# Pooling matmuls of the last two tiles in other PSUM banks, and a narrower wait ahead of the first attention units

**Trace summary.** One profiled execution on the slowest core, in us unless ns is written; L12 is line 12 of the kernel. 1 busy time (PEld: TensorE's weight loads), 2 busy tenths in 40 slices (PEclk: granted clock), 3 DMA queues, 4 the chain that ended last, 5 costly groups with the idle time before them and its releaser, 6 DMA issues.

```text
span 1034.7 us, 17157 instructions; the slowest of 8 cores (1030.1 to 1034.7 us)
## 1 busy us (share of the span) xinstructions
PE 959.0 (93%) x5624; PEld 473.0 (46%) x5624; DVE 430.6 (42%) x903; ACT 386.4 (37%) x729; POOL 211.1 (20%) x284
## 2 busy tenths in 40 slices
PE   2799799999988988899998999999999999999998
PEld 0355344444445775444443444444444444444443
DVE  4366465666663654555777312121331212121111
ACT  3366566666656884236675111112100211111000
POOL 1255243333332002432533120000000000010000
PEclk9899899999998999999999999999999999999999
DMA  8988243322217899600332083442188244449371
GB/s 219 250 197 177 84 95 72 71 57 67 75 29 191 185 251 260 134 1 2 45 53 41 1 134 53 73 82 41 47 135 166 52 82 75 68 68 146 65 150 61
DMA packets 68357, 104.82 MB, mean 101 GB/s; under 512 B 28464, under 2 KB 39472, under 8 KB 66096
## 3 DMA queue, kind: packets, MB, share of 16 engines
q0 software_dynamic: 28672, 50.99, 32.0%
q1 hardware_dynamic: 39168, 52.59, 16.4%
q10 hardware_dynamic: 432, 0.16, 0.1%
HBM read 142.13 MB, written 12.58 MB: 150 GB/s over the span
## 4 chain that ended last, share of the span: by engine, by line
PE 79%; DMA 6%; DVE 6%; issue 5%; ACT 4%; ACTq 0%; DVEq 0%; SPq 0%; POOLq 0%
PE psall L728 15%; PE psall L705 15%; PE psall L695 14%; PE psall L391 12%; PE psall L536 5%; DMA arena<-xt 3%; PE psall L600 3%; PE psall L484 2%; PE psall L547 2%; PE psall L502 2%; PE psall L506 2%; DVE arena L1099 2%; DMA v_scr<-arena 2%; PE psall L564 1%; PE psall L413 1%
## 5 line engine op out<-in xcount | busy, mean ns | idle before, releaser
L391 PE MATMUL psall<-arena 128*128 128x512 bf16 x1032 | 243.0, 387 | 22.6 <-DVE arena L1099 18.1
L705 PE MATMUL psall<-arena 128*128 128x512 bf16 x704 | 166.3, 379 | 1.9 <-DVE arena L1251 1.9
L695 PE MATMUL psall<-arena 128*128 128x512 bf16 x704 | 166.3, 379 | 0.0
L391 PEld LDWEIGHTS psall<-arena 128*128 128x128 bf16 x1032 | 98.2, 99 | 140.0 <-issue 40.5
L1313 DVE TENSOR_TENSOR arena<-arena,psall 128x512 bf16<-128x512 f32 x88 | 60.5, 688 | 242.8 <-PE psall L705 239.7
L728 PE MATMUL psall<-arena 128*128 128x512 bf16 x704 | 152.3, 379 | 2.2 <-DVE arena L1313 2.2
L1005 ACT ACTIVATE arena<-psall 128x512 f32<-128x512 f32 x88 | 52.5, 597 | 254.1 <-PE psall L695 254.0
L728 PEld LDWEIGHTS psall<-arena 128*128 128x128 bf16 x704 | 68.8, 98 | 85.7 <-issue 3.2
L705 PEld LDWEIGHTS psall<-arena 128*128 128x128 bf16 x704 | 68.8, 98 | 85.2 <-issue 2.3
L695 PEld LDWEIGHTS psall<-arena 128*128 128x128 bf16 x704 | 68.9, 98 | 83.1
L1099 DVE SCALAR_TENSOR_TENSOR arena<-psall,arena 128x128 bf16<-128x128 f32 x320 | 87.1, 344 | 29.8 <-ACT arena L801 29.5
(11 more groups left out here) (117 smaller groups left out, 906.5 us busy)
## 6 DMA issues: line engine op xcount, KB each, us to landing
arena<-w_gu_t POOLq DMA_DIRECT2D x22, 1024.0 KB, 9.2
arena<-w_in_t SPq DMA_DIRECT2D x12, 1024.0 KB, 14.1
arena<-w_d_t POOLq DMA_DIRECT2D x8, 1408.0 KB, 15.9
arena<-xn SPq DMA_DIRECT2D x16, 512.0 KB, 3.7
arena<-xr SPq DMA_DIRECT2D x4, 2048.0 KB, 18.0
outT<-arena SPq DMA_DIRECT2D x32, 256.0 KB, 3.7
arena<-xt POOLq DMA_DIRECT2D x4, 1024.0 KB, 21.6
v_scr<-arena SPq DMA_DIRECT2D x32, 128.0 KB, 3.7
```

The lines of the kernel that those rows point to most:

```text
L391: ins = pe.matmul(psb[bank], lhsT=xs(T, kc), rhs=wch[c][:, kc * 512:(kc + 1) * 512], start=kc == 0, stop=kc == 7)
L695: ins = pe.matmul(psb[2 + (2 * n) % 4], lhsT=w[:, kc * 512 + fl * 128: kc * 512 + fl * 128 + 128], rhs=hnh[:, kc * 1024 + t2 * 512: kc * 1 ...
L705: ins = pe.matmul(psb[3 + (2 * n) % 4], lhsT=w[:, kc * 512 + 256 + fl * 128: kc * 512 + 256 + fl * 128 + 128], rhs=hnh[:, kc * 1024 + t2 * ...
```

**Starting point.**

| what | value |
| --- | --- |
| measured time, median of 3 runs | 1038.39 us (1037.96 to 1039.62) |
| the profiled execution's own time | 1036.3 us |
| span of the traced core in it (cores: 1030.1 to 1034.7) | 1034.7 us |
| granted TensorE clock, mean of each core | 0.987 to 0.99 |
| TensorE busy | 959.0 us, 93% |
| VectorE busy | 430.6 us, 42% |
| ScalarE busy | 386.4 us, 37% |
| GpSimd busy | 211.1 us, 20% |
| TensorE's share of the chain that ended last | 79% |

**Task.**

```python
def parallel_mixer(xn, cos, sin, w_in, q_norm_g, k_norm_g, pool_w, pool_scale, w_out):
    proj = xn @ w_in                                   # 1024 -> 3072
    q, k, v, u = jnp.split(proj, [1536, 2048, 2560], axis=-1)
    q = rope_partial(rms_norm(q, q_norm_g), cos, sin) * (HEAD_DIM ** -0.5)
    k = rope_partial(rms_norm(k, k_norm_g), cos, sin)
    # three dilated branches per head, merged by their softmax denominators
    attn = dilated_attention(q, k, v)
    pooled = pool_mixer(u, pool_w, pool_scale)
    return jnp.concatenate([attn, pooled], axis=-1) @ w_out

def pool_mixer(u, pool_w, pool_scale):
    # per channel group: trailing mean over 2, 4, 8, 16 positions minus the token,
    # then a 128x128 map of the group, then a scale per channel
    ...

def layer(h):
    h = h + parallel_mixer(rms_norm(h), ...)
    h = h + memory_cross_attention(rms_norm(h), rms_norm(mem), ...)
    return h + swiglu_ffn(rms_norm(h), w_gate_up, w_down)
```

**Patch.** Tiles 30 and 31 do both pooling products in banks 4 and 5 instead of bank 7. Conv of tile 30 no longer waits for the last copy of tile 29 but for the norm of the last k unit to have read bank 4; conv of tile 31 waits for the transposed q of tile 31 to have left bank 5. Attention unit 0 waits for all but the last two u evictions, unit 1 for all of them as before. The PV product of unit 0, the first to write bank 4, waits for the last pooling copy of tile 30.

```diff
--- before.py
+++ after.py
@@ -110,6 +110,11 @@
 def x_place(T):
 
     return 4096 * ((T // 4 + 2) % 3) + 1024 * (T % 4) if T < 16 else 2048 * ((T // 2 - 8) % 3) + 1024 * (T % 2)
+
+
+def pool_bank(T):
+
+    return {30: 4, 31: 5}.get(T, 7)
 
 
 def last_reader_of_x(T):
@@ -421,17 +426,22 @@
                 pe.wait_ge(s_ust, UU[(T, "u")])
                 if first:
                     pe.wait_ge(s_s0, 16)
+                elif T < 30:
+                    pe.wait_ge(s_pooled, T - 16)
+                elif T == 30:
+                    pe.wait_ge(s_qs, len(QK))
                 else:
-                    pe.wait_ge(s_pooled, T - 16)
+                    turned_wait(pe, PAIR[(31, ("q0", "q1"))] - 1)
+                bank = psb[pool_bank(T)]
                 un, up = ust[T % 3], ust[(T - 1) % 3]
                 for g in range(4):
                     b0 = (512 if first else 0) + g * 128
-                    pe.matmul(psb[7][:, g * 128:(g + 1) * 128], lhsT=un[:, g * 128:(g + 1) * 128], rhs=Bm[:, b0:b0 + 128],
+                    pe.matmul(bank[:, g * 128:(g + 1) * 128], lhsT=un[:, g * 128:(g + 1) * 128], rhs=Bm[:, b0:b0 + 128],
                               start=True, stop=False)
-                    ins = pe.matmul(ap2(psb[7], 0, 128, g * 128, [[8, 16]]), lhsT=up[:, g * 128:(g + 1) * 128],
+                    ins = pe.matmul(ap2(bank, 0, 128, g * 128, [[8, 16]]), lhsT=up[:, g * 128:(g + 1) * 128],
                                     rhs=Bedge[:, g * 16:(g + 1) * 16], start=False, stop=not first)
                     if first:
-                        ins = pe.matmul(ap2(psb[7], 0, 128, g * 128, [[8, 16]]), lhsT=un[:, g * 128:(g + 1) * 128],
+                        ins = pe.matmul(ap2(bank, 0, 128, g * 128, [[8, 16]]), lhsT=un[:, g * 128:(g + 1) * 128],
                                         rhs=Bedge[:, 64 + g * 16:64 + (g + 1) * 16], start=False, stop=True)
                 ins.then_inc(s_conv, 1)
 
@@ -440,7 +450,7 @@
                     pe.wait_ge(s_poolw, 1)
                 pe.wait_ge(s_dst, T - 15)
                 for g in range(4):
-                    ins = pe.matmul(psb[7][:, g * 128:(g + 1) * 128], lhsT=poolw[:, g * 128:(g + 1) * 128],
+                    ins = pe.matmul(psb[pool_bank(T)][:, g * 128:(g + 1) * 128], lhsT=poolw[:, g * 128:(g + 1) * 128],
                                     rhs=dst[T % 2][:, g * 128:(g + 1) * 128], start=True, stop=True)
                 ins.then_inc(s_pmm, 1)
 
@@ -478,7 +488,7 @@
                     pe.wait_ge(s_trA, 32)
                     pe.wait_ge(s_trD, 48)
                 if u <= 1:
-                    pe.wait_ge(s_ust, len(UU))
+                    pe.wait_ge(s_ust, len(UU) - 2 + 2 * u)
                 for (pc, n, kst, qmv, _, _) in s_items(h, r4, g):
                     b = b0 + pc // 512
                     ins = pe.matmul(psb[b][:, pc % 512: pc % 512 + n], lhsT=kst, rhs=qmv, start=True, stop=True)
@@ -494,8 +504,8 @@
                     pe.wait_ge({2: l_v16, 1: l_v4, 0: l_v1}[g][h % 2], 16 * (h // 2 + 1))
                 if g == 2 and c >= 2:
                     pe.wait_ge(s_fin, c - 1)
-                if u == 3:
-                    pe.wait_ge(s_pooled, 16)
+                if u in (0, 3):
+                    pe.wait_ge(s_pooled, 15 if u == 0 else 16)
                 first = g == 2
                 its = s_items(h, r4, g)
                 for n_, (pc, n, _, _, vt, (oc, od)) in enumerate(its):
@@ -828,12 +838,12 @@
                             act.wait_ge(s_poolw, 1)
                             act.wait_ge(s_trig, 1)
                         act.activation(out=ap2(pooled, 0, 128, (T - 16) * 8, [[2048, 4], [128, 16], [1, 8]]),
-                                       in_=ap2(psb[7], 0, 128, 0, [[128, 4], [8, 16], [1, 8]]), func=AF.Copy).then_inc(s_pooled, 1)
+                                       in_=ap2(psb[pool_bank(T)], 0, 128, 0, [[128, 4], [8, 16], [1, 8]]), func=AF.Copy).then_inc(s_pooled, 1)
                     if back == 2 and what == "u" and T >= 16:
                         act.wait_ge(s_conv, T - 15)
                         if T >= 18:
                             act.wait_ge(s_pmm, T - 17)
-                        act.activation(out=dst[T % 2], in_=psb[7], func=AF.Copy).then_inc(s_dst, 1)
+                        act.activation(out=dst[T % 2], in_=psb[pool_bank(T)], func=AF.Copy).then_inc(s_dst, 1)
                     if back == 1:
                         if what == "v":
                             act.wait_ge(s_unit, UNIT[u])
```

**Estimate beforehand.** The prediction took TensorE (93% busy) to bound the kernel, waiting where the change acts. PV 3.3 us earlier, with about 3 us surviving the masks' load, became 1038.4 - 3.1 = 1035.3 us, range 1033.2 to 1037.5.

**Outcome.** New time over old: 0.9962, so close to no change.

The changed kernel takes 1035.29 us where the kernel before took 1039.38 us (medians of 22 runs each). The ratio is 0.9962, 95% interval 0.9948 to 0.9976: about 4 us faster (2.5 to 5.4), against 3.1 us forecast.

The account below looks back on a forecast made before the run.

Parts of the forecast that it names:

- the clock: TensorE at half clock, 1.2 GHz, by 322 to 328: a shorter pause may return up to some 2 us, counted little.
- the last masks: Load landing at 330.6, needed by the sixth attention unit: about 3 us of the gain can survive there.
- The sum for the waits: From tile 30's convolution to attention's first PV product: shorter TensorE waits start PV at about 324.6, 3.3 us earlier.
- The other side: In attention, earlier start shifts work against DMA-fed waits; longer stalls return the gain and 1 us more: 1039.5; slower 0.04.

**Why the prediction was right, and what it sized wrongly.**

The kernel became 4 us faster (0.38%, interval 0.24% to 0.52%); the forecast was 3.1 us, and its time of 1035.3 us was met almost exactly by 1035.29. That exact hit is luck: the forecast started from 1038.4 us, the median of three runs, and the kernel before took 1039.38 us over 22, so that a gain about 1 us larger than forecast ended at the forecast time. In the traces two terms were too pessimistic, the clock and the last masks.

**The main cause is the waits taken out of the chain between TensorE and ScalarE.** At the turn from projections to attention, TensorE stood still three times for ScalarE to empty a bank: 1.17, 1.47 and 1.33 us on the traced core. From the start of the last projection matmul to the first PV product it took 12.04 us before and 8.37 after, as means over eight cores, and 626.9 and 626.8 us from the output projection on. Tested one at a time, moving only the banks of the last two pooling tiles gave 2.25 us at the first PV product, and narrowing only the wait of the first score unit gave 1.45 us. They add up to the 3.67 us of both. Part of each is clock that came back, but not most: on cores whose stretch at half clock stayed as long as before, about 7 us, the banks alone brought the first PV product from 12.0 to 10.0 us, and the score wait alone to 10.6.

**The sum for the waits** said 3.3 us at the first PV product; 3.67 us was measured. Its steps hold one by one on the traced core: the first score unit goes 4.5 us after the start of the last projection matmul, held by the last transposed copy (forecast 4.4); the convolution of tile 31 no longer waits; ScalarE is then the thread, with the last pooling matmuls waiting 0.43 us for its copy; and the first PV product goes at 8.5 us there (forecast 8.7).

**The clock** was the term that was sized too small. The prediction saw that TensorE was at half clock there and counted little for it, since the pause would mostly remain. In fact the half-clock stretch shrank from 7 to 10 us on every core to 3 to 4 us on four cores, and on the other four there was none. What that is worth was measured apart: with all waits left in place and only idle TensorE time filled with matmuls that nobody reads, the clock stayed up, the first PV product came 1.2 us earlier (10.85 instead of 12.04 after the start of the last projection matmul), and attention, without the pauses that the profile puts down to "issue", was 0.7 us shorter as a mean, all of it on the three cores whose stretch had been 10 us. At equal clock the waits are worth 10.85 - 8.2 = 2.65 us at the first PV product (8.2 is the mean of the four cores of the changed kernel that kept the upper clock). So of the 3.67 us at the first PV product about 2.65 us is waiting removed and 1.0 us is clock that the shorter waiting gave back; attention without its pauses added 0.8 us.

**The cap by the last masks** (a load that lands about 13 us after its issue and that the sixth attention unit needs) was expected to leave only 3 us of the gain there. TensorE hardly waits for it. VectorE's mask multiplications on core 4 and on core 1 of the changed kernel, sixth unit:

```profile
325.19 0.69 DVE L1186 TENSOR_TENSOR arena<-arena 128x1024 bf16<-128x1024 bf16 x1 [0.78 <-DMA arena<-masks]
```

```profile
336.95 0.69 DVE L1186 TENSOR_TENSOR arena<-arena 128x1024 bf16<-128x1024 bf16 x1 [4.46 <-DMA arena<-masks]
```

and TensorE at the sixth PV product (17 matmuls) of the same two cores:

```profile
326.44 0.64 PE L512 MATMUL psall<-arena 128*128 128x64 bf16 x17
```

```profile
339.04 0.64 PE L512 MATMUL psall<-arena 128*128 128x64 bf16 x17
```

Neither has an idle time in front of it: TensorE still had older units to do when the masks came. The longest wait of TensorE in front of this product on any core after the change is 0.38 us. Part of that is chance. On cores 1, 2 and 5 the masks landed late (15.4 to 17.6 us after the start of the last projection matmul, 12.5 to 14.8 on the others), and on just these cores TensorE had been held by pauses of 1.07 to 2.76 us a few units earlier. Without the pauses it would have waited for the masks, by an estimate from the rows of these cores 1 us on cores 2 and 5 and more on core 1. The landing time of a load is a floor for the unit that needs it, but the prediction took off a fifth of a microsecond (3.3 to 3.1) without setting that floor against the time at which TensorE would get there: the sixth PV product, at 334.88 us before, would have come at 331.6, just behind the masks' landing at 330.6 and their multiplication of 0.69 us.

**The other side**, that an earlier start would run into longer stalls in attention, did not come. Those pauses of TensorE put down to "issue" were, from the first PV product to the output projection, 2.5 us a core after the change, 3.6 before, and 2.2 to 2.3 with the banks alone, the score wait alone and the idle time filled. One core differs from the next by more than that (0.3 to 5.4 us before, 0.7 to 5.6 after), so no part of the 4 us is put down to them. The slowest core of the changed kernel's traced pass had the most, among them this one, in the middle of one PV product (TensorE's timeline, and the busy time of the stretch behind it):

```profile
330.42 0.57 PE L512 MATMUL psall<-arena 128*128 128x64 bf16 x14
333.75 0.23 PE L512 MATMUL psall<-arena 128*128 128x64 bf16 x3 [2.76 <-issue]
```

```profile
333.90:337.30 3.40, 3.40 (x35) 2.40 (x33) 0.34 (x1) 1.51 (x2) 0.00 (x0) 0.50 0.52 112
```

What came right behind the pause was slow too: the granted clock was 0.50 for the next 3.4 us.

A single such core makes a faster kernel look slower in its trace: 1036.7 us of span against 1034.7 before. Its last projection matmul was 3.3 us later (319.2 against 315.9), and up to there the two programs are the same.

**What to carry to other kernels.**

Where a chain of small matmuls and copies goes through one PSUM bank, each round pays the copy's time and the hand-over, here 1.17 and 1.33 us of idle TensorE ahead of the last two convolutions for a copy of 0.6 us; at the end of a stage, banks that the stage has finished with can take the last rounds, and a wait is to name the units whose banks are really taken. The Trainium skill, page "PSUM — Partial Sum Buffer", section "PSUM bank collisions raise a hardware error", has it that PSUM is to be guarded with semaphores by bank and quadrant; the trace agrees as far as it goes, with the convolution in bank 4 from 322.70 running beside the copy out of bank 7 from 322.82. When a wait is taken out of a stretch at half clock, count the clock as a term of its own, and compare kernels from a common point inside the run, core by core, before comparing spans.

**What the runs showed of the hardware that was not expected.**

The same instructions met two fates of the clock in one pass: after the change cores 0 to 3 fell to 1.2 GHz about 4.5 us after the start of the last projection matmul and cores 4 to 7 did not, with 1.45 and 1.47 us of busy TensorE in the 2 us ahead of it on cores 4 and 1. It cost little at the first PV product (8.6 against 8.2 us), since ScalarE sets the pace there (busy for all of the 2 us from 325.20 on core 1). And TensorE can stop in the middle of a group of matmuls that wait for nothing the profile shows, for 2.76 us in the row above, while the DMA engines are at a share of about 1.1; that this is code being loaded was not tried.
